# Group B's x: the sample tokens' piece in buffers of its own, asked for before the gate stage of A and normed first

**Trace summary.** How to read it: one execution, slowest core, us unless ns; L and a number is a source line. 1 busy time by engine, 2 the same in 40 slices (tenths; PEclk the granted TensorE clock), 3 DMA queues, 4 the chain that set the end, 5 groups by cost and what they waited for, 6 DMA issues and landing times.

```text
span 2603.6 us, 44771 instructions; the slowest of 8 cores (2583.2 to 2603.6 us)
## 1 busy us (share of the span) xinstructions
PE 2321.8 (89%) x15905; PEld 1485.9 (57%) x15905; DVE 1323.9 (51%) x2867; ACT 887.1 (34%) x1528; POOL 659.0 (25%) x718
## 2 busy tenths in 40 slices
PE   3888999979987899975669999989999999999996
PEld 1467787557435565553446754434445777776774
DVE  3657434774235844874442136656302787885003
ACT  2665533542214533543222133333111333332111
POOL 0336522540002733542341002120010111210003
PEclk9999998999999999997879999999999999999998
DMA  8666584336984873338885879999888898886964
GB/s 207 119 147 118 108 161 83 66 65 120 191 160 99 190 136 70 61 82 240 242 229 115 177 129 183 181 192 168 171 152 152 157 181 166 172 172 131 201 121 126
DMA packets 86569, 386.71 MB, mean 149 GB/s; under 512 B 9552, under 2 KB 20048, under 8 KB 58448
## 3 DMA queue, kind: packets, MB, share of 16 engines
q0 software_dynamic: 39888, 268.58, 60.1%
q1 hardware_dynamic: 46464, 115.27, 13.7%
HBM read 609.32 MB, written 43.07 MB: 251 GB/s over the span
## 4 chain that ended last, share of the span: by engine, by line
PE 68%; DMA 11%; DVE 9%; issue 6%; ACT 3%; POOL 2%; POOLq 1%; SPq 0%; DVEq 0%; ACTq 0%
PE psum L887 23%; PE psum L911 12%; PE psum L832 9%; PE psum L466 7%; PE psum L549 5%; PE psum L596 3%; DMA t_sj<-sstT 3%; DMA t_xr<-xrb 3%; PE psum L772 2%; DMA o_sst_s<-t_sj 1%; DMA t_xst<-xsm 1%; DVE t_caccb L1520 1%; PE psum L928 1%; DMA t_xst<-xl 1%; DVE t_mix L1722 1%
## 5 line engine op out<-in xcount | busy, mean ns | idle before, releaser
L887 PE MATMUL psum<-t_h,t_wslot 128*128 128x512 bf16 (+2 forms) x4224 | 694.3, 326 | 11.3 <-DMA t_wslot<-w_up 9.9
L887 PEld LDWEIGHTS psum<-t_h,t_wslot 128*128 128x128 bf16 x4224 | 409.6, 97 | 296.1 <-issue 19.6
L1370 ACT ACTIVATE t_fa<-psum,t_cpk 128x510 f32<-128x510 f32 (+2 forms) x264 | 177.2, 672 | 450.4 <-PE psum L887 347.7
L911 PE MATMUL psum<-t_actT,t_wslot 128*128 128x321 bf16 (+1 forms) x1936 | 322.0, 328 | 1.7 <-DVE t_fa L1938 0.9
L911 PEld LDWEIGHTS psum<-t_actT,t_wslot 128*128 128x128 bf16 x1936 | 188.3, 97 | 135.4 <-issue 2.9
L832 PE MATMUL psum<-t_mix,t_wslot 128*128 128x321 bf16 (+1 forms) x1536 | 259.8, 333 | 5.5 <-ACT t_accw L1328 3.1
L1927 DVE SCALAR_TENSOR_TENSOR t_fa<-psum,t_cpk,t_fa 128x510 f32<-128x510 f32 (+2 forms) x264 | 151.0, 572 | 183.3 <-ACT t_fa L1370 183.3
L832 PEld LDWEIGHTS psum<-t_mix,t_wslot 128*128 128x128 bf16 x1536 | 152.2, 99 | 111.7 <-issue 8.6
L1979 DVE TENSOR_TENSOR t_accf<-t_accf,t_sqf 128x510 f32<-128x510 f32 (+2 forms) x32 | 23.2, 726 | 316.1 <-ACT t_sqf L1396 316.1
L2095 POOL TENSOR_TENSOR t_cacc<-t_cacc,t_caccb 128x512 f32<-128x512 f32 (+2 forms) x88 | 116.4, 1324 | 240.6 <-DVE t_caccb L1520 140.5
L2085 POOL DMA_DIRECT2D t_wslot<-w_up x88 | 48.2, 548 | 474.3 <-PE psum L887 409.8
(11 more groups left out here) (305 smaller groups left out, 3558.5 us busy)
## 6 DMA issues: line engine op xcount, KB each, us to landing
t_wslot<-w_up POOLq DMA_DIRECT2D x88, 1024.0 KB, 11.0
t_wslot<-w_in POOLq DMA_DIRECT2D x76, 1024.0 KB, 9.6
t_wslot<-w_down POOLq DMA_DIRECT2D x64, 704.0 KB, 7.4
t_wslot<-w_out POOLq DMA_DIRECT2D x32, 1024.0 KB, 12.8
t_wslot<-w_v POOLq DMA_DIRECT2D x16, 1024.0 KB, 9.0
t_sj<-sstT SPq DMA_DIRECT2D x32, 512.0 KB, 5.7
o_sst_s<-t_sj SPq DMA_DIRECT2D x32, 512.0 KB, 8.0
t_xst<-xl SPq DMA_DIRECT2D x16, 512.0 KB, 15.3
```

The source lines that it names most:

```text
L887: o = pe.matmul(bk[:, 0:n], W[:, kk * 128:(kk + 1) * 128], h[:, k, c0:c0 + n], start=(k == 0), stop=(k == 15))
L911: o = pe.matmul(bk[ck][:, 0:n], W[:, k * 128:(k + 1) * 128], actT[g][:, kk, c0:c0 + n], start=(kk == 0), stop=(kk == 43))
L1370: a.activation(fa[q][z][:, o0:o0 + w], pb("fconv", g, c, z, ck)[:, 2:2 + w], AF.Identity, bias=fcw[:, ch, 3:4], scale=fcw[:, ch, 2:3]).the ...
```

**Starting point.**

| | us |
|---|---|
| Time before, median of 3 runs | 2631.02 (2627.87 to 2635.82) |
| Profiled execution, span of the slowest core (core 1) | 2603.6 |
| Spans of the eight cores in it | 2583.2 to 2603.6 |
| PE busy in the span | 2321.8 (89%) |
| DVE, ACT, POOL busy | 1323.9, 887.1, 659.0 |
| Median span of die 0, die 1 | 2596.4, 2595.3 |

**Task.**

```python
def decoder_layer(x, ssm_state, ssm_conv_state, ffn_conv_state, p):
    h = rms_norm(x, p["norm_mix_pre"])
    proj = h @ p["w_in"]
    a_u, a_v, z, xbc, dt_raw = (columns of proj)
    gate_out, chunk_v = chunk_spatial_gate(a_u, a_v, ...)
    ssm_out, new_ssm, new_ssm_conv = ssd_mixer(z, xbc, dt_raw, ssm_state, ssm_conv_state, ...)
    mix = jnp.concatenate([gate_out, ssm_out], axis=-1) @ p["w_out"]
    x = x + rms_norm(mix, p["norm_mix_post"])
    f, new_ffn_conv = conv_ffn(rms_norm(x, p["norm_ffn_pre"]), ffn_conv_state, ...)
    return x + rms_norm(f, p["norm_ffn_post"]), ...
```

**Change tried.** Piece 2 gets four buffers of its own (`xstS`, 2 KB per partition each, in space that stage sA leaves free) and semaphores of its own. SyncE asks for it after the end of stage sA, ahead of the gate stage of A. The order of the norms in wA becomes 2, 0, 1: the steps on ScalarE, VectorE and TensorE are set out in tables by unit (TensorE's means after units 2, 7 and 11), and the last writes of `hB` in the stage are four rows of piece 1 after unit 15, in place of the sixteen rows of piece 2.

```diff
--- before.py
+++ after.py
@@ -214,6 +214,7 @@
     cstage = place(57, "cstage", [128, 4, 128])
     xst = [place(24.5 + 16 * i, "xst", [128, 16, 256]) for i in range(2)]
     xstB = [place(89 + 16 * i, "xst", [128, 16, 256]) for i in range(2)]
+    xstS = [place(at, "xst", [128, 4, 128]) for at in (8, 10, 14, 16)]
     hL = place(89, "hL", [128, 16, 1024], BF16)
     hA = place(121, "hA", [128, 16, 517], BF16)
     h7 = place(137.25, "h7", [128, 16, 128], BF16)
@@ -301,7 +302,7 @@
     wload = [sig("w_loaded%d" % i) for i in range(NSLOT)]
     wdt_in = sig("wdt_in")
     const_in = sig("const_in")
-    x_in = [[sig("x_in%d_%d" % (i, p)) for p in range(4)] for i in range(2)]
+    x_in = [[sig("x_in%d_%d" % (i, p)) for p in range(4)] for i in range(3)]
     aux_in = sig("aux_in")
     ws_in = [sig("ws_in%d" % i) for i in range(4)]
     cv_in = [sig("cv_in%d" % i) for i in range(2)]
@@ -402,14 +403,15 @@
         o.then_inc(sx.h, sx.ev("nmean", g, p))
 
     def norm_before(g, p):
+        if g == "B":
+            return {2: ("A", 1), 0: ("B", 2), 1: ("B", 0)}[p]
         if p:
             return (g, p - 1)
-        b = {"L2": "L1", "A": "L2", "B": "A"}[g]
-        return (b, len(PIECES[b]) - 1)
+        return ({"L2": "L1", "A": "L2"}[g], 1)
 
     def pe_dt(pe, g):
         h, t0 = H[g], TB[g]
-        pe.wait_ge(dq.h, dq.of("hT", g, len(PIECES[g]) - 1))
+        pe.wait_ge(dq.h, dq.of("hT", g, 1))
         if g == "L1":
             pe.wait_ge(wdt_in.h, wdt_in.of("wdt"))
         for i in range(NTILE[g]):
@@ -850,8 +852,8 @@
             for ck in range(len(WCOL[g])):
                 unit(f, ck, W)
             pe_wdone()
-            if g == "A" and f % 5 == 4:
-                pe_norm(pe, "B", f // 5)
+            if g == "A" and f in NPE:
+                pe_norm(pe, "B", NPE[f])
 
     def pe_chain_mean(pe, g, which):
 
@@ -971,17 +973,35 @@
 
         return t[:, f, 0:n, :].rearrange("p a b -> p (a b)")
 
-    XT = {("B", 0): xstB[0], ("B", 1): xstB[1], ("B", 2): xstB[0]}
+    XT = {("B", 0): xstB[0], ("B", 1): xstB[1]}
     for _g in ("L1", "L2", "A"):
         for _p in range(2):
             XT[_g, _p] = xst[_p]
     NS = (0, 1, 2, 1)
 
+    def x_rows(g, p, k):
+
+        w = PIECES[g][p][1]
+        return xstS[k][:, :, :] if (g, p) == ("B", 2) else XT[g, p][:, 4 * k:4 * k + 4, 0:w]
+
+    def x_row(g, p, k):
+
+        w = PIECES[g][p][1]
+        return xstS[k // 4][:, k % 4, :] if (g, p) == ("B", 2) else XT[g, p][:, k, 0:w]
+
+    NPE = {2: 2, 7: 0, 11: 1}
+    NACT = {0: [(2, 0), (2, 1)], 1: [(2, 2), (2, 3)], 3: [(0, 0)], 4: [(0, 1)], 5: [(0, 2)], 6: [(0, 3)],
+            8: [(1, 0), (1, 1)], 9: [(1, 2), (1, 3)]}
+    NADD = {0: [(2, 1)], 1: [(2, 2), (2, 3)], 4: [(0, 1)], 5: [(0, 2)], 6: [(0, 3)], 9: [(1, 1), (1, 2)], 10: [(1, 3)]}
+    NRS = {3: 2, 8: 0, 12: 1}
+    NOUT = {3: (2, 0, 8), 4: (2, 8, 16), 8: (0, 0, 4), 9: (0, 4, 8), 10: (0, 8, 12), 11: (0, 12, 16),
+            12: (1, 0, 4), 13: (1, 4, 8), 14: (1, 8, 12), 15: (1, 12, 16)}
+
     def act_nsq(a, g, p, k):
 
         w = PIECES[g][p][1]
-        a.wait_ge(x_in[p % 2][k].h, x_in[p % 2][k].of(g, p))
-        if (g, p, k) == ("B", 0, 0):
+        a.wait_ge(x_in[p if g == "B" else p % 2][k].h, x_in[p if g == "B" else p % 2][k].of(g, p))
+        if (g, p, k) == ("B", 2, 0):
             a.wait_ge(de.h, de.of("mixg", "A", 15))
         first = g == "L1"
         before = None if first else (("L1", 0) if (g, p) == ("L2", 0) else norm_before(g, p))
@@ -991,7 +1011,7 @@
             a.wait_ge(dq.h, dq.of("nadd", *before, 3 if k == 1 else 2))
         if k == 3:
             a.wait_ge(dq.h, dq.of("nadd", g, p, 1))
-        a.activation(NQ(g, p)[:, NS[k], :, 0:w], XT[g, p][:, 4 * k:4 * k + 4, 0:w], AF.Square
+        a.activation(NQ(g, p)[:, NS[k], :, 0:w], x_rows(g, p, k), AF.Square
                      ).then_inc(aq.h, aq.ev("nsq", g, p, k))
 
     table_now = [None]
@@ -1331,12 +1351,13 @@
             for f, ck in ((0, 0), (1, 0), (2, 0), (0, 1), (1, 1), (3, 0), (2, 1), (3, 1)):
                 evac(f, ck)
         for f in range(4 if g == "B" else 0, 16):
-            if g == "A" and f in (5, 10, 15):
-                act_nrs(a, "B", f // 5 - 1)
+            if g == "A" and f in NRS:
+                act_nrs(a, "B", NRS[f])
             for ck in range(len(WCOL[g])):
                 evac(f, ck)
-            if g == "A" and f % 5 < 4 and f < 15:
-                act_nsq(a, "B", f // 5, f % 5)
+            if g == "A":
+                for p, k in NACT.get(f, ()):
+                    act_nsq(a, "B", p, k)
 
     def act_sqx(a, g, f):
 
@@ -1476,7 +1497,7 @@
         if k0 == 0:
             v.wait_ge(aq.h, aq.of("nrs", g, p))
         for k in range(k0, k1):
-            o = v.scalar_tensor_tensor(H[g][:, k, c0:c0 + w], XT[g, p][:, k, 0:w], nmp[:, k:k + 1], nrs[:, 0:w], MUL, MUL)
+            o = v.scalar_tensor_tensor(H[g][:, k, c0:c0 + w], x_row(g, p, k), nmp[:, k:k + 1], nrs[:, 0:w], MUL, MUL)
         if k1 == 16:
             o.then_inc(dq.h, dq.ev("hT", g, p))
 
@@ -1898,18 +1919,15 @@
                 dve_h2A(v, 2 * f + 1)
             dve_accw(v, g, f)
             if g == "A":
-                if 1 <= f % 5 < 4 and f < 15:
-                    dve_nadd(v, "B", f // 5, f % 5)
-                if f in (5, 10, 15):
-                    if f == 5:
-                        v.wait_ge(mm.h, mm.of("gu", "A", 15, 1))
-                        v.wait_ge(dq.h, dq.of("hx"))
-                        v.tensor_copy(hB[:, :, 0:3], hx[:, :, :])
-                if 6 <= f < 10 or 11 <= f < 15:
-                    k = 4 * (f % 5)
-                    dve_nout(v, "B", f // 5 - 1, k - 4, k)
-                if f == 15:
-                    dve_nout(v, "B", 2, 0, 16)
+                for p, k in NADD.get(f, ()):
+                    dve_nadd(v, "B", p, k)
+                if f == 3:
+                    v.wait_ge(mm.h, mm.of("gu", "A", 15, 1))
+                    v.wait_ge(dq.h, dq.of("hx"))
+                    v.tensor_copy(hB[:, :, 0:3], hx[:, :, :])
+                if f in NOUT:
+                    p, k0, k1 = NOUT[f]
+                    dve_nout(v, "B", p, k0, k1)
 
     def dve_up(v, g):
         if g == "B":
@@ -2301,9 +2319,9 @@
             src = xm_d[2 + p] if p < 2 else xsm_d
         w = PIECES[g][p][1]
         for k in range(4):
-            s.dma_start(out=XT[g, p][:, 4 * k:4 * k + 4, 0:w],
-                        in_=src[:, 4 * k * w:(4 * k + 4) * w].rearrange("p (a b) -> p a b", b=w)
-                        ).then_inc(x_in[p % 2][k].h, x_in[p % 2][k].dma(g, p))
+            x = x_in[p if g == "B" else p % 2][k]
+            s.dma_start(out=x_rows(g, p, k), in_=src[:, 4 * k * w:(4 * k + 4) * w].rearrange("p (a b) -> p a b", b=w)
+                        ).then_inc(x.h, x.dma(g, p))
 
     def sp_after(s, st):
         n = STAGES.index(st) + 1
@@ -2329,16 +2347,15 @@
         s.dma_start(out=GT["A"]["wst"][:, :], in_=wsT_d["p"][:, :]).then_inc(ws_in[0].h, ws_in[0].dma("A"))
         sp_after(s, "sA")
         s.dma_start(out=GT["A"]["Q"][:, :, :].rearrange("p a b -> p (a b)"), in_=bsp_d[:, :]).then_inc(q_in.h, q_in.dma("A"))
+        sp_x(s, "B", 2)
 
         s.wait_ge(sx.h, sx.of("gs", "A", 15))
         sp_x(s, "B", 0)
         for k in range(4):
             s.wait_ge(x_in[0][k].h, x_in[0][k].of("B", 0))
         sp_x(s, "B", 1)
-        s.wait_ge(dq.h, dq.of("hT", "B", 0))
-        sp_x(s, "B", 2)
-
-        s.wait_ge(dq.h, dq.of("hT", "B", 2))
+
+        s.wait_ge(dq.h, dq.of("hT", "B", 1))
         s.dma_start(out=sconv[:, :, :], in_=sconvT[:, :, :]).then_inc(aux_in.h, aux_in.dma("sconv"))
         s.wait_ge(mm.h, mm.of("mo", "A", 15, 0))
         for f in range(20):
```

**Effect.** Faster: a run takes 0.5% less time than it did.

| | before | after |
|---|---|---|
| Time, median us | 2631.02 | 2616.99 |
| Ratio to before | | 0.995, 95% interval 0.9933 to 0.9968 |
| Profiled execution, slowest core, us | 2603.6 | 2615.4 |
| Stage wA, first matmul on `w_out` to first matmul of stage xB, us, eight cores | seven at 121.8 to 123.7, core 1 at 136.2 | all at 119.4 to 121.1 |

The kernel is 0.5% faster, some 13 us. The profiled execution of the changed kernel is nevertheless 12 us longer than that of the kernel before. The next lines say why that is no contradiction: the span of the profiled execution, 2615.4 us, belongs to a time of 2616.99 us, so a time lies only 1.6 us above its slowest core's span. The first profile of before, at 2603.6 us, was then an execution of about 2605 us, while the eleven timed ones took 2622.7 us or more.

The account below looks back on a forecast made before the run. The prediction took TensorE to set the pace in stage wA, with core 4 setting the end once core 1's wait goes. It summed 2.6 us (late load) and 2.2 us (shorter tail) to about 5 us: 2626 us, range 2613 to 2636.

Parts of the forecast that it names:

- how often the wait sets the end: Stage wA, late load of piece 2: about 13 us, on core 1 alone; core 4 then sets the end, so 2.6 us.
- The larger case: Stage wA: most executions have a core held up as core 1 was; full 15 us, 2616 us; faster by over 0.3%: 0.28.
- the term: Removing the late load of piece 2 in stage wA: of about 13 us on core 1 the metric gets 2.6 us.
- the end of the stage: After wA's last unit: four double-width rows, about 2.1 us, replace sixteen taking 4.3 us; gives 2.2 us on every core.
- next to nothing is paid in the gate stage: Gate stage of A: the early 1 MB meets a stage whose weights are not late; no cost counted.
- The strongest counter-case: Gate stage: early transfer delays bias table and weight loads, late wait rare in timed runs; 2640 us; slower 0.09.
- Less traffic in the stage: Rival in the experiments: gain comes from 1 MB less among wA's transfers; 0.996 with early request, 1.000 if asked inside wA.
- The order of the norms: Rival in the experiments, end of wA: short tail and order bring the gain; early request alone gives 1.000 (0.999 to 1.001).

**Why the prediction was right on the direction and short on the size.**

**The main cause.** In the kernel before, the sample piece of x is asked for only when the first piece is normed, some 33 us before TensorE needs its sum. On the cores that are not held up the quarters land in 8 to 19 us (median of the four), mostly in under 12. On 7 of 24 cores in three profiled executions they took 14.5 to 36.0 us, ScalarE's squares waited for them in order, and TensorE stood 1.6 to 11.0 us before the small matmul. Where it stood 3.4 us or more, it ran the unit behind at a lowered clock, in 8.1 to 9.0 us in place of 6.9. The last stage of group A then took 125.3 to 136.2 us in place of 121.8 to 123.7. The change moves the request some 145 us ahead of its old place, and in sixteen cores of two profiles no core waits: the stage takes 119.2 to 121.1 us everywhere. With the early request alone, all else as before, it took 122.0 to 123.7 us on all eight cores, and with the request put off by some 25 us in the old kernel all eight cores waited, 12.7 to 20.2 us, and the time rose to 2629.66 us, from 2618.29 for the unchanged kernel beside it.

Only the slowest core counts, and in each of the three profiles it was a core that had been hit. If each core is hit with a chance of 7 in 24, and on its own, at least one of eight is hit in some 94% of executions; that is an estimate. The recorded spans agree. In 59 executions of the unchanged kernel, in two later series, the slowest core lies 13.7 us above the mean of the eight; in 21 executions of the three kernels that ask early enough, in one of these series, it lies 7.7 us above it. In that series their mean time is 2605.8 us, against 2614.4 for the unchanged kernel, so the late request costs about 9 us there. The waits are not the only thing that sets the slowest core. In the third profile two neighbouring cores, one of them without a wait, ran the next stage at a granted clock of 0.79 and 0.80 and took some 20 us longer to the next output projection; and the changed kernel itself, in its first series and with no wait in its profile, has its slowest core 12.1 us above the mean.

**The step that failed: how often the wait sets the end.** The prediction found this wait on core 1, sized it at 13 us, saw that the other seven cores had none, and gave the metric 2.6 us of it, the lead of core 1 over the next core. That held for the execution in the profile and not for the usual one: the time fell by some 13 us and not by 5. The table of times held the hint: the profiled span was 2603.6 us and the times 2627.9 to 2635.8, which was read as a fixed cost of 27 us outside the span. The fixed cost is 1.6 us (2616.99 against a span of 2615.4), so the profile was of an execution faster than every timed one. In the two later series it would be among the fastest too: 4 of the 59 executions of the unchanged kernel took less than 2605.3 us, and their mean is 2615.4. But the first series is slower than the later ones for both kernels, by some 16 us for the kernel before and 12 us for the changed one, and what does that is not shown. So a part of the 27 us may be a difference between series and no hint of the wait.

The larger case, that most executions have a core held up as core 1 was, was named, with 2616 us for it, but held to be the less likely: a gain of over 0.3% had a chance of 0.28. That 2616 us is so close to the measured 2616.99 is in part luck, as it takes the full 15 us for every execution, and the traces account for about half of that.

**What the term is worth.** In each of the three profiles of before, give every core the stage time of the changed kernel, that is, 2.6 us less on a core that did not wait and down to 120.5 us on one that did. The slowest core then falls from 2603.6 to 2598.4 us, from 2610.1 to 2605.8 and from 2618.7 to 2607.5: 5.2, 4.3 and 11.2 us, in the mean 6.9, of which 2.6 are the end of the stage. That is an estimate worked out from the stage times. It assumes that lost time passes through to the end, and the run with the later request bears that out: 18.9 us more in the stage, 18.7 us more in the span of the mean core.

**The step that held: the end of the stage.** The prediction put 2.2 us on this: VectorE has four rows of 256 tokens to write after the last unit, in place of sixteen rows of 128. The sixteen took 4.3 us together, the four take 1.7 and not the 2.1 of the prediction, and the gap before the next stage went from 6.4 to 3.8 us on every core, 2.6 us. With the early request alone, in the old order, the gap stayed 6.4 us. The next stage does not lose it again: from its first matmul to its last of the projection it takes 134.3 us in the mean after the change, as in the first profile before. In the times these 2.6 us do not stand out: the medians of the counted executions with the old order and an early request are 2605.2 and 2604.4 us, with the new order 2604.8.

**The step that held: next to nothing is paid in the gate stage.** The strongest counter-case was that 1 MB more in the gate stage would hold up its bias table or the weights. From the first matmul of group A's gate stage to its first on `w_out` the cores took 73.3 us in the mean before (71.6 to 77.1, three profiles) and 73.8 us after (71.6 to 75.5, two). In the first profile of each, TensorE waited 0.4 to 4.1 us for the bias table before, and at most 4.0 us after.

**Against the rivals.** Less traffic in the stage is not the cause: with the piece asked for inside the stage, right behind the others, it landed after 49 to 56 us, still in time, no core waited, and the kernel took 2604.4 us in the median of its counted executions, against 2605.2 us with the request ahead of the gate stage. The order of the norms is not the main cause either: with the old order and the early request all the outliers of the stage were gone.

**Why the landing is so uneven.** From 715 to 755 us the sixteen DMA engines are 0.99 to 1.02 busy (cores 1 and 4 of the first profile), mostly with the weights, which come by another queue: on core 1, from 715 to 775 us, GpSimd's queue has 89.0% of the engines' time and SyncE's 7.6%. The Trainium skill, "DMA: Bandwidth & Descriptors", section "Queues, rings and completion order", says that each engine takes turns between the queues that have work, a whole packet at a time. The trace agrees in that both queues move data side by side there. What sets a core's share in one execution, so that the same 256 KB land in 8 us on one core and in 36 on another, no run here shows.

**The clock.** On core 1 the wait of 11.0 us made the stage 12.5 us longer than on the slowest other core, and the unit behind the wait took 8.96 us, where core 4 has 6.91. TensorE's granted clock on core 1 was 1.00 up to 765 us, while it worked; it then stood still, and the clock was 0.82 from 765 to 770 us and 0.50, the lower of its two levels, from 770 to 775 (window, its length, PE, PEld, DVE, ACT, POOL, granted clock, DMA share, GB/s):

```profile
765.00:770.00 5.00, 0.00 (x0) 0.00 (x0) 0.62 (x2) 1.35 (x3) 0.53 (x1) 0.82 0.86 159
770.00:775.00 5.00, 0.00 (x0) 0.00 (x0) 5.00 (x13) 3.23 (x7) 0.00 (x0) 0.50 0.65 134
```

The Trainium skill, "TensorE: Matmul & The Clock Gate", Part 1, says that the low clock (1.2 GHz) is the resting state and activity gives the full 2.4 GHz; the trace agrees. The wait does not end with the landing: the last quarter landed at 770.2 us and the small matmul began at 775.9, as VectorE, held up with the sums, also had rows of the piece before to write.

**What stays open.** The measured gain is some 13 us (8 to 18 by the interval), the traces account for 4 to 11, and the later series gives 9. The runs do not decide whether the rest is chance: the unchanged kernel, timed against itself, came to 0.9972 once and to 1.0 once, and the changed kernel was only 6.0 us below its run of 0.9972. For the first series, where the 13 us were measured, the spans of the kernel before are on record for the one profiled execution alone.

**What to carry to other kernels.**

When the time is that of the slowest of eight cores, a wait that a profile shows on one core is not that core's affair: look at more than one execution, and compare the profiled span with the times before you call it rare. A load that is asked for late, while the weights keep the DMA engines busy, should be judged by its slow landings, 36 us here, and not by the usual ones of 9; the cheapest mend is to ask earlier, even if the landing then takes longer. And put the shortest work behind the last unit of a stage, as every core pays for it in every execution, 2.6 us here.

**What was not expected of the hardware.**

In one execution of the kernel before, the requests of 256 KB, four of them, took a median of 36.0 us to land on core 1 and 9.6 us on core 4, with the DMA engines about equally busy. Busy times from 735 to 755 us in the first profile of before (window, its length, PE, PEld, DVE, ACT, POOL, granted clock, DMA share, GB/s), core 1, then core 4:

```profile
735.00:755.00 20.00, 20.00 (x93) 8.96 (x92) 0.69 (x1) 1.08 (x2) 1.58 (x3) 1.00 1.01 187
```

```profile
735.00:755.00 20.00, 19.95 (x92) 8.96 (x92) 5.08 (x10) 4.92 (x9) 1.59 (x3) 1.00 0.99 192
```

DVE and ACT on core 1 are nearly idle, as they wait for the piece, while the transfers run on at 187 GB/s. On core 1 the last of the four issues held SyncE for 15.1 us, where the three before it took 0.4 to 0.7 us:

```profile
L2304 SPq DMA_DIRECT2D t_xst<-xsm x4: 379/609/15082, 732.2 to 733.9; - x4
```

The three figures are the shortest, the median and the longest duration of an issue in ns. On the cores that did not wait in that profile the longest was 1.9 to 3.5 us. Over the three profiles of this kernel it was 3.4 to 19.4 us on the seven cores that were held up and at most 3.6 us on the others but for one, which had 9.1 us and a slow landing (19.3 us) without a wait. Long issues and slow landings so come together; which of them brings the other is not shown.
